# One decoder layer on one core: the down products and down slabs of an expert placed behind the next expert's gate and up products

## What was changed

The order of loads and products is moved by one expert: PE does the gate and up products of expert e and then the down products of expert e-1, and the slabs are loaded in that order, so that the ring holds down slabs of e-1 behind gate and up slabs of e. For the last expert all its gate and up slabs come first, then the down slabs of experts 30 and 31. A down slab is one DMA start with 16 KB of consecutive bytes for each partition (its rows are spread over partitions in fours instead of in twos); only the last two slabs are loaded in two halves of 1 MB. The turning of the activations is eight small products per half instead of two transposes, copied back by one ACT instruction instead of two; for the last expert the turns stand between and behind the down slabs of expert 30. ACT runs a sigmoid on one column ahead of the first expert.

```diff
-    def expert_slab_source(e, s, half=0):
+    def expert_slab_source(e, s):
 
         if s < UNIT_SLABS:
             return w_gate_up[0, bass.ds(e, 1), 2 * P * s:2 * P * (s + 1), :].rearrange("a (p k) n -> p (a k n)", k=2)
-        at = 2 * P * (2 * (s - UNIT_SLABS) + half)
-        return w_down[0, bass.ds(e, 1), at:at + 2 * P, :].rearrange("a (p k) n -> p (a k n)", k=2)
+        at = 4 * P * (s - UNIT_SLABS)
+        return w_down[0, bass.ds(e, 1), at:at + 4 * P, :].rearrange("a (p k) n -> p (a k n)", k=4)
...
+        def place_of(e, s):
+
+            if s < UNIT_SLABS:
+                return s if e == 0 else SLABS * (e - 1) + UNIT_SLABS + s
+            return min(SLABS * e + 2 * UNIT_SLABS, EXPERTS * SLABS - 2) + s - UNIT_SLABS
+
         def slot_of(i, j, s, extra):
 
-            return (EXPERTS * SLABS + s if extra else (i * TURNED + j) * SLABS + s) % SLOTS
+            return (EXPERTS * SLABS + s if extra else place_of(i * TURNED + j, s)) % SLOTS
...
+            return 16 * (place_of(i * TURNED + j, s) // SLOTS + 1)
+
+        def done_through(i, j, s, extra):
+
+            return i * (TURNED * SLABS) + (j * SLABS + s + 1) if extra else place_of(i * TURNED + j, s) + 1
...
+            def load(i, j, e, s, extra):
+
+                at = slot_of(i, j, s, extra)
+                if not extra and place_of(e, s) < SLOTS:
+                    first_free(at)
+                else:
+                    for b in range(2):
+                        sp.wait_ge(tile_done[b], done_through(i, j - 1, s, True) if extra else place_of(e, s) - SLOTS + 1)
+                rows = expert_slab_source(e, s)
+                if not extra and place_of(e, s) >= EXPERTS * SLABS - 2:
+                    for half in range(2):
+                        at_half = slice(2 * D * half, 2 * D * (half + 1))
+                        sp.dma_start(in_rows[at][:, at_half], rows[:, at_half]).then_inc((slot_in[at], last_in[s % 2])[half], 16)
+                else:
+                    sp.dma_start(in_rows[at], rows).then_inc(slot_in[at], 16)
+
+            for e in range(EXPERTS + 1):
+                for s in range(UNIT_SLABS):
+                    if e < EXPERTS and (e, s) != (0, 0):
+                        load(*divmod(e, TURNED), e, s, False)
+                for s in range(UNIT_SLABS, SLABS):
+                    if e >= 1:
+                        load(*divmod(e - 1, TURNED), e - 1, s, False)
...
                 def turn_act(u):
                     pe.wait_ge(act_ready, i * (2 * TURNED) + (2 * j + u + 1))
-                    for kk in range(2):
-                        mm = pe.transpose(pa[:, T * u + P * kk:T * u + P * (kk + 1)], actv[:, u, P * kk:P * (kk + 1)], ident[:, :])
-                    mm.then_inc(at_out, 1)
+                    for k in range(4):
+                        for at in (slice(0, ROWS), slice(ROWS, P)):
+                            mm = pe.matmul(pa[at, T * u + ROWS * k:T * u + ROWS * (k + 1)], actv[:, u, ROWS * k:ROWS * (k + 1)],
+                                           ident[:, at], start=True, stop=True)
+                            if k == 3:
+                                mm.then_inc(at_out[at.start // ROWS], 1)
...
+            def first_expert():
+                begin, slab, last_slabs, _, gather_next, _, _ = pieces(0, 0, 0)
+                first_blocks((0, 1))
+                begin()
+                for s in range(KD - 2):
+                    first_blocks(range(s + 2, min(s + 3, KD)))
+                    first_rows_in(s)
+                    slab(s)
+                first_rows_in(KD - 2)
+                first_rows_in(KD - 1)
+                turn_gates()
+                last_slabs()
+                for q in range(2):
+                    gather_next(q)
+                for t in range(NT):
+                    open_accumulators(t)
+
+            def next_expert(e):
+
+                begin, slab, last_slabs, own_one_hot, gather_next, own_turn_act, _ = pieces(*divmod(e, TURNED), 0)
+                _, _, _, turn_one_hot, _, turn_act, down_slab = pieces(*divmod(e - 1, TURNED), 0)
+                begin()
+                slab(0)
+                turn_act(0)
+                turn_act(1)
+                slab(1)
+                turn_one_hot()
+                slab(2)
+                gather_next(0)
+                slab(3)
+                gather_next(1)
+                for t in range(NT):
+                    slab(4 + t)
+                    if e >= 2:
+                        combine(*divmod(e - 1, TURNED), t)
+                if e == EXPERTS - 1:
+                    own_one_hot()
+                last_slabs()
+                pe.wait_ge(gather_read, 2 * e + 2 + KD)
+                if e == EXPERTS - 1:
+                    pe.wait_ge(prt_ready, EXPERTS)
+                    pe.wait_ge(grow_ready, EXPERTS)
+                pe.wait_ge(act_turned, 2 * e)
+                down_slab(0)
+                down_slab(1)
+                if e == EXPERTS - 1:
+                    own_turn_act(0)
+                down_slab(2)
+                down_slab(3)
+                if e == EXPERTS - 1:
+                    pe.wait_ge(act_turned, 2 * EXPERTS - 1)
+                    own_turn_act(1)
+
+            def last_down():
+                _, _, _, _, _, _, down_slab = pieces(*divmod(EXPERTS - 1, TURNED), 0)
+                pe.wait_ge(act_turned, 2 * EXPERTS - 1)
+                down_slab(0)
+                down_slab(1)
+                pe.wait_ge(act_turned, 2 * EXPERTS)
+                for t in range(NT):
+                    combine(*divmod(EXPERTS - 1, TURNED), t)
+                down_slab(2)
+                down_slab(3)
+                for t in range(NT):
+                    combine(EXPERTS // TURNED, 0, t)
...
+                def turned_acts():
+                    for b in range(2):
+                        act.wait_ge(at_out[b], i * (2 * TURNED) + (2 * j + 2))
+                    act.activation(actT[:, :, :], pa[:, :].rearrange("p (k r) -> p k r", k=KD), ACT.Copy).then_inc(act_turned, 2)
...
+            def first_expert():
+                _, gathered, sigmoid, _, _, _ = pieces(0, 0, 0)
+                act.activation(sig[:, 0, 0:1], zero[:, 0:1], ACT.Sigmoid).then_inc(table_in, 1)
+                act.wait_ge(table_in, 1)
+                for q in range(2):
+                    gathered(q)
+                    sigmoid(q)
+
+            def next_expert(e):
+                own_one_hot, gathered, sigmoid, own_turned, _, _ = pieces(*divmod(e, TURNED), 0)
+                one_hot_turned, _, _, _, turned_acts, down_hi = pieces(*divmod(e - 1, TURNED), 0)
+                turned_acts()
+                one_hot_turned()
+                gathered(0)
+                gathered(1)
+                if e == EXPERTS - 1:
+                    own_one_hot()
+                sigmoid(0)
+                sigmoid(1)
+                if e == EXPERTS - 1:
+                    for u in range(2):
+                        own_turned(u)
+                down_hi()
...
+            def next_expert(e):
+                next_group, own_gate_rows, units, _ = pieces(*divmod(e, TURNED), 0)
+                _, gate_rows, _, down_lo = pieces(*divmod(e - 1, TURNED), 0)
+                gate_rows()
+                next_group()
+                if e == EXPERTS - 1:
+                    own_gate_rows()
+                units()
+                down_lo()
...
```

More of the change, by code:

```diff
@@ L225, in decoder_layer @@
         slot_in = [sem(f"slot_in{i}") for i in range(SLOTS)]
-        second_in = [sem(f"second_in{i}") for i in range(SLOTS)]
-        last_in = sem("last_in")
+        last_in = [sem(f"last_in{i}") for i in range(2)]
         raw_in = [sem(f"raw_in{q}") for q in range(RAW)]
@@ L340, in decoder_layer @@
         act_ready = sem("act_ready")
-        at_out = sem("at_out")
+        at_out = [sem(f"at_out{b}") for b in range(2)]
         act_turned = sem("act_turned")
+        table_in = sem("table_in")
         d_hi = sem("d_hi")
@@ L476, in first_free @@
                     sp.wait_ge(h2_split, NT)
[L478 to L499, removed]
@@ L501, in _ @@
-            for e in range(EXPERTS):
-                expert(*divmod(e, TURNED), e, False)
+            def load(i, j, e, s, extra):
[12 more added lines that the diff above has]
+                    sp.dma_start(in_rows[at], rows).then_inc(slot_in[at], 16)
@@ L509, in _ @@
                         at = i * TURNED + (j + 1 - EXPERTS)
-                        expert(i, j, sp.value_load(over_i[0:1, bass.ds(at, 1)], min_val=0, max_val=EXPERTS - 1), True)
+                        e = sp.value_load(over_i[0:1, bass.ds(at, 1)], min_val=0, max_val=EXPERTS - 1)
+                        for s in range(SLABS):
+                            load(i, j, e, s, True)
             for t in range(NT):
@@ L1023, in combine, with pieces @@
                             mm.then_inc(combined[b], 1)
-            def expert(i, j, shift, first=False):
+            def pieces(i, j, shift):
```

(142 more changed lines are left out.)

20 lines of the change are left out of this document (7 added, 13 removed).

## The program it belongs to

```python
def expert_block(args):
    xblk, e = args
    gu = jnp.matmul(xblk, w_gate_up[e]) + b_gate_up[e]
    g = jnp.minimum(gu[:, 0::2], SWIGLU_LIMIT)
    u = jnp.clip(gu[:, 1::2], -SWIGLU_LIMIT, SWIGLU_LIMIT)
    act = (u + 1.0) * (g * jax.nn.sigmoid(SWIGLU_ALPHA * g))
    return jnp.matmul(act, w_down[e]) + b_down[e]
...
return jnp.zeros((t, d), h.dtype).at[buf_tok].add(yb * buf_w[:, None].astype(h.dtype))
```

## The kernel as it stood

| what | before |
|---|---|
| median of 3 runs | 1366.8 us (1366.47 to 1368.03) |
| the profiled execution, its own time | 1365.13 us |
| its span in the trace | 1363.2 us, granted clock 0.998 |
| PE busy | 1255.9 us (92%) |
| DVE, ACT busy | 458.1 us (34%), 351.2 us (26%) |
| the DMA queue of the weights | 67584 packets, 464.02 MB |
| chain that ended last | PE 51%, DMA 42%, DVE 3%, ACT 2%, issue 1% |
| DMA, 600 to 1320 us | 425 to 426 GB/s, busy share 1.01 |
| PE busy, 600 to 1320 us | 646.50 of 720 us |

### One profiled run, no edit

The page is one execution under the profiler, slowest core; times in us unless marked ns, Lnnn a source line. Parts: engine busy times, 40 slices in busy tenths (PEclk is TensorE's granted clock), DMA queues, the critical chain, the costliest instruction groups (busy, mean ns, idle before and its releaser), DMA issues.

```text
span 1363.2 us, 15981 instructions
## 1 busy us (share of the span) xinstructions
PE 1255.9 (92%) x6697; PEld 651.4 (48%) x6697; DVE 458.1 (34%) x835; ACT 351.2 (26%) x589; POOL 48.6 (4%) x74
## 2 busy tenths in 40 slices
PE   7999999999999999999888998889899888899987
PEld 5887799888775333333333333333333323333332
DVE  5768677677874211111111211111121111111112
ACT  5656676455532111111111111111111111111111
POOL 3000001022300000000000000000000000000000
PEclk9999999999999999999999999999999999999999
DMA  9554345434498999999999999999999999999996
GB/s 281 176 169 139 115 179 186 154 130 157 149 342 354 384 424 425 427 427 425 426 423 425 427 425 426 424 426 423 425 428 425 426 425 424 424 426 427 425 426 250
DMA packets 69454, 470.28 MB, mean 345 GB/s; under 512 B 5572, under 2 KB 5648, under 8 KB 36736
## 3 DMA queue, kind: packets, MB, share of 16 engines
q1 hardware_dynamic: 67584, 464.02, 83.5%
q0 software_dynamic: 1792, 5.18, 1.5%
HBM read 468.12 MB, written 1.05 MB: 344 GB/s over the span
## 4 chain that ended last, share of the span: by engine, by line
PE 51%; DMA 42%; DVE 3%; ACT 2%; issue 1%; SPq 0%; DVEq 0%; ACTq 0%
DMA raw<-in_w_gate_up 21%; PE pu L631 16%; PE pt L1048 13%; DMA beyond_rows<-in_w_gate_up 10%; DMA freed<-in_w_gate_up 10%; PE pb L1076 8%; PE pu L669 5%; PE pu L1020 2%; PE pb L981 1%; PE pa L1084 1%; PE pt L868 1%; PE pa L880 1%; DMA raw<-in_w_in 1%; ACT w_hi L1187 1%; DVE w_lo L1516 1%
## 5 line engine op out<-in xcount | busy, mean ns | idle before, releaser
L1048 PE MATMUL pt<-freed,xeT 128*64 128x512 f32 x768 | 176.0, 598 | 26.2 <-DMA freed<-in_w_gate_up 26.2
L631 PE MATMUL pu<-w_hi,part_a 128*128 128x512 f32 x512 | 168.1, 401 | 3.3 <-DVE part_a L1534 1.9
L1516 DVE TENSOR_TENSOR w_lo<-raw,w_hi 128x2048 fp32r<-128x2048 f32 x55 | 126.5, 2318 | 51.2 <-ACT w_hi L1187 51.2
L1048 PE MATMUL pt<-raw,xeT 128*64 128x512 f32 x512 | 119.9, 599 | 23.2 <-DMA raw<-in_w_gate_up 23.2
L1925 DVE TENSOR_SCALAR gm<-pt 128x256 f32<-128x256 f32 x64 | 27.2, 424 | 260.9 <-PE pt L1048 260.9
L1048 PEld LDWEIGHTS pt<-freed,xeT 128*64 128x64 f32 x768 | 50.7, 136 | 131.4 <-issue 82.3
L1187 ACT ACTIVATE w_hi<-raw 128x2048 fp32r<-128x2048 f32 x55 | 103.9, 1909 | 24.7 <-PE pu L631 17.3
L631 PEld LDWEIGHTS pu<-w_hi,part_a 128*128 128x128 f32 x512 | 97.4, 190 | 26.2 <-issue 4.1
L631 PE MATMUL pu<-w_lo,part_a 128*128 128x512 f32 x256 | 100.8, 394 | 0.0
L1943 DVE SCALAR_TENSOR_TENSOR d_parts<-pb,g_row,d_parts 128x512 fp32r<-128x512 f32 x32 | 24.0, 751 | 226.8 <-ACT d_parts L1471 226.8
L1076 PE MATMUL pb<-freed,actT 128*64 128x512 f32 x384 | 89.5, 601 | 0.1
(11 more groups left out here) (309 smaller groups left out, 1548.4 us busy)
## 6 DMA issues: line engine op xcount, KB each, us to landing
freed<-in_w_gate_up SPq DMA_DIRECT2D x48, 2048.0 KB, 34.9
raw<-in_w_gate_up SPq DMA_DIRECT2D x32, 2048.0 KB, 35.0
freed<-in_w_down SPq DMA_DIRECT2D x48, 1024.0 KB, 33.5
raw<-in_w_in SPq DMA_DIRECT2D x40, 1024.0 KB, 5.2
work<-in_w_gate_up SPq DMA_DIRECT2D x16, 2048.0 KB, 34.4
beyond_rows<-in_w_gate_up SPq DMA_DIRECT2D x16, 2048.0 KB, 35.2
gates_rows<-in_w_gate_up SPq DMA_DIRECT2D x16, 2048.0 KB, 34.0
raw<-in_w_down SPq DMA_DIRECT2D x31, 1024.0 KB, 33.2
```

Of the source, the lines that this page charges most:

```text
L631: last_mm = pe.matmul(dst, stat_parts[a], move_parts[b], start=first and q == 0, stop=last and q == 2)
L1048: mm = pe.matmul(pt[ROWS * b:ROWS * (b + 1), u, :], xe[:, s, :], rows[:, at:at + N], start=False, stop=s == KD - 1, skip_group_check=True)
L1516: dve.tensor_tensor(w_lo[:, g % RING, :, :], raw[:, g % RAW, :, :], w_hi[:, g % RING, :, :], ALU.subtract).then_inc(lo_ready, 1)
```

## Expected

The weight stream was taken to bound most of the expert stage. From 1366.8 us, 10 us for the stream and 2.4 us for the tail came off and 1 us for the start was added: 1355.5 us, range 1352.5 to 1363.5 us.

## Measured

New time over old: 0.9978, so close to no change.

The changed kernel takes 1364.0 us (median of 12 runs, 1360.47 to 1367.38); the kernel before, measured beside it, 1366.49 us (12 runs, 1363.55 to 1368.03). The ratio is 0.9978 (95% interval 0.9968 to 0.9989): faster by 2.5 us, where 11 us had been forecast. Its profiled execution took 1362.96 us, with a span of 1361.1 us.

What follows compares the result with a forecast made beforehand.

Steps and rivals of the forecast that it cites:

- What bounds it: Most of the expert stage: the weight stream bounds, DMA is full, so hiding SwiGLU behind other products gains nothing there.
- The stream: Weight loads in the expert stage: down slabs at 4.89 us instead of 5.06 save 0.33 us an expert, some 10 us.
- The tail: Last down products: only those of the last 1 MB half, about 1.9 us, follow the last landing; 2.4 us less.
- The start: Start of the weight stream: the next expert's first slabs carry the turns and free places unevenly; 1 us lost.
- The two holes: Start of the stream, PE freeing places late: 92 and 247 GB/s for 5 us each; the first was to stay.
- The end: Behind the last down products: the last scaling and additions stay; no term in the sum.

## Review

### Why the prediction was wrong

The main cause of the measured outcome is that the weight stream bounds the expert stage of both kernels, and that down slabs in one start of 16 KB pieces made it quicker by only 0.137 us an expert (29.635 to 29.498 us), where 0.33 us had been forecast. The expert stage became 4.1 us shorter, and 1.9 us of this were given back while the output was stored. Down slabs in the new form, put alone into the kernel before, moved 170.68 MB in 400 us, as the changed kernel does (170.63); the new order with down slabs in the old form moved 169.85, as the kernel before does (169.84). The ratio is 0.9978 (0.9968 to 0.9989).

- **What bounds it: right.** DMA was forecast to be full in the expert stage and to hide whatever PE saves there. The new order alone gained nothing (1367.46 us, ratio 1.0009).
- **The stream, 10 us forecast, 4.2 us measured by its rate in 31 experts: right in kind, wrong in size.** This is the step that failed. The forecast took 4.89 us for each gate and up slab, read between products that waited for them, and put all the rest of an expert's 29.69 us on the two down slabs, 5.06 us each, so that their form seemed to cost 0.17 us a slab. The 29.69 us were the mean of two experts of 29.88 and 29.50 us: in the first, one landing came 7.73 us after the landing before it, where 7.38 us is usual, and these 0.35 us went to the down slabs as well. By the second expert alone the same sum would have given 4.97 us for a down slab. The mean by bytes over 400 us is 29.635 us an expert and 4.94 us a slab before. The form costs 0.069 us a down slab, which makes 4.92 us for a gate and up slab and 4.98 us for a down slab. Gate and up slabs in halves as well confirmed the price: 0.075 us a slab.
- **From the rate to the time.** Not all of the 4.2 us reached PE. Counted from its first expert product, PE's last wait for a slab ended after 912.8 us before (912.4 and 912.5 us in two more traces of the same stage) and after 910.0 us in the changed kernel (910.8 us in the trace without the branch): 1.6 to 2.8 us sooner. With the new form alone it was 910.2 us. A slab has landed when the last of its 16 parts has. The parts of the slab of that wait landed over 6.5 to 6.9 us in the three traces of the old form and order, and over 8.4 to 9.8 us in the traces of the changed kernel (with and without the branch), of the new form alone and of the new order alone. By the packet records the bytes of 31 experts were in 3.2 to 3.8 us sooner with the new form, but the slowest part of a slab lay further behind the others; why it did is open.
- **The tail, 2.4 us forecast, 1.3 us found: too large.** It was said that only the products of the last 1 MB half, 1.9 us, would stand behind the last landing. PE has no wait from 1337.95 us on: down products of two experts, the turns and token sums, 12.3 us, lie behind the last landing that it waits for, and the last slab's 3.6 us begin at 1346.63 us without a wait. The products bound the tail and not the last landing. Behind the last wait PE ran 13.6 us in all three traces of the old form and order, 13.8 us with the new form alone, and 12.3 us in both traces of the new form and order. As a whole the new order gained little: from the first expert product to the last down product it took 0.3 to 0.7 us more than the old with down slabs in the old form, and 0.8 to 1.6 us less with the new form. These are single traces, and the first of the two had the lower clock.
- **The start, 1 us lost as forecast: not found.** The two holes moved 108 and 308 GB/s where they had moved 92 and 247, and from 428 to 480 us the mean was 364 GB/s in place of 361.
- **The end, taken as unchanged: missed.** From the last token sums to the end the kernel before took 7.27 us (7.1 in a second trace) and the changed one 9.13 us. Two 16 KB packets of the instruction queue fall into it. The first came while PE stood in its branch over the unused passes, and the issue of the store's second transfer took 1.13 us before and 1.45 us after, beside 0.34 us in both kernels without the branch. The second, 1.5 us long, stood ahead of the last eight pieces of the store in the changed kernel, and the slowest store landed after 4.7 us in place of 3.1. In the kernel before it came right behind the last piece. With PE's branch and the passes taken out, both packets were gone and both kernels took 6.0 us there. So the packets belong to this branch and its code; why the second came ahead of the store's last pieces in every kernel with a new form or order and behind them in both traces of before is not settled.

The Trainium skill, "Runtime: NRT & Kernel Launch", section "Instruction fetch mechanics", says that instructions are fetched by DMA in 16 KiB blocks and that a taken branch to a block outside the two held "forces a DMA fetch of the target page before execution can continue". The traces agree: PE stays 3.6 us in the branch in the changed kernel (1352.87 to 1356.50 us), a packet of 16 KB lies within that time, and it is gone with the branch. The packet that held up the store came 1.2 us after the branch had ended.

Stage by stage in the traces, the expert stage went from 926.4 to 922.3 us (4.1 us less: 2.8 us up to the last wait, 1.3 us behind it) and the end became 1.9 us longer; with the part ahead of the experts 0.15 us longer, that is the 2.1 us by which the spans differ.

### What to carry to other kernels

Where DMA is full, read its rate from bytes over a long stretch, not from the starts of a few waiting products: slabs of 2 MB gave 4.81 to 5.06 us by the one reading, and 4.92 to 4.98 us by the other. One landing that was 0.35 us late, spread over two experts and multiplied by 31, made more than 5 us of a forecast of 10 us. A load form is worth its price times the number of slabs at most (here 0.07 us for 2 MB), and reordering compute under such a stream raised no rate here. Look at what shares the DMA engines with the last store: a branch over unused code near the end cost 3.1 us in the trace here, more than the change gained.

### What the runs showed of the hardware

Short falls of TensorE's clock come in all these kernels, and runs with a lower mean clock tend to be the longer ones. Windows of the second trace of the kernel before, and then of the first:

```profile
155.00:158.00 3.00, 1.26 (x15) 0.97 (x15) 1.90 (x4) 0.92 (x3) 0.54 (x1) 1.00 0.71 207
158.00:162.00 4.00, 4.00 (x24) 3.91 (x21) 0.42 (x1) 3.77 (x5) 0.00 (x0) 0.57 0.45 175
```

```profile
155.00:158.00 3.00, 1.11 (x13) 0.90 (x15) 2.05 (x4) 1.08 (x3) 0.54 (x1) 1.00 0.68 199
158.00:162.00 4.00, 4.00 (x37) 3.83 (x34) 0.42 (x1) 3.61 (x5) 0.00 (x0) 1.00 0.47 181
```

PE was busy for 1.26 of 3 us ahead of the fall in the one and for 1.11 of 3 us in the other, where the clock stayed at 2.4 GHz; in the one it went to 1.2 GHz for 3.4 us. The second trace has four such falls, two of them ahead of the experts, and its first expert product starts at 430.75 us instead of 427.79 us. Of the 12 runs with it, the one at a mean clock of 0.998 took 1364.89 us, the three at 0.992 took 1367.76 to 1370.03 us, and the fastest, 1363.45 us, stood at 0.996. Where DMA bounds the stage the falls cost no rate: the changed kernel with its down slabs in halves ran at a mean clock of 0.984 and kept 169.85 MB in 400 us.

The form of a load has a small price even when every piece is 8 KB or more: in the packet records of the kernel before, an 8 KB packet of the weights takes 313.8 ns and a 16 KB packet 615.7 ns (means of the later half), 0.095 us on a 2 MB slab with 16 packets of 8 KB on each engine against 8 of 16 KB.
